# Mixed tokens of the RWKV projections refilled slice by slice behind the preceding path

**Profile.** One profiled execution on the slowest core, in us unless ns is written; L12 is line 12 of the kernel. 1 busy time (PEld: TensorE's weight loads), 2 busy tenths in 40 slices (PEclk: granted clock), 3 DMA queues, 4 the chain that ended last, 5 costly groups with the idle time before them and its releaser, 6 DMA issues.

```text
span 3831.3 us, 76444 instructions
## 1 busy us (share of the span) xinstructions
PE 3480.1 (91%) x33328; PEld 3223.4 (84%) x33328; DVE 1557.9 (41%) x2167; ACT 1286.4 (34%) x2024; POOL 339.0 (9%) x686
## 2 busy tenths in 40 slices
PE   4998999989789989999698599898999989899996
PEld 3997999979549879998488488877999979799996
DVE  1435443231351254433534744455443244354422
ACT  2223443222442244432423322223443222344421
POOL 1000000000121000000001432200000000000000
PEclk9999999999995899999699699999999999899997
DMA  4554223353203342243332000024223343222221
GB/s 156 157 150 157 82 81 96 106 158 105 72 1 117 101 142 82 82 115 96 114 99 60 19 20 15 17 63 138 82 82 95 106 154 106 68 70 82 80 79 47
DMA packets 450247, 350.01 MB, mean 91 GB/s; under 512 B 14652, under 2 KB 417100, under 8 KB 449596
## 3 DMA queue, kind: packets, MB, share of 16 engines
q1 hardware_dynamic: 439776, 308.58, 27.2%
q0 software_dynamic: 9616, 35.34, 2.9%
q10 hardware_dynamic: 608, 2.36, 0.2%
HBM read 333.44 MB, written 12.79 MB: 90 GB/s over the span
## 4 chain that ended last, share of the span: by engine, by line
PE 84%; DVE 8%; issue 3%; DMA 2%; ACT 2%; POOL 1%; POOLq 0%; DVEq 0%; ACTq 0%
PE ps L610 59%; PE ps L950 6%; PE ps L876 3%; PE ps L878 2%; PE ps L877 2%; PE ps L676 2%; DMA raw<-in_ada_w 1%; PE ps L705 1%; DVE XMf L1905 1%; PE ps L738 1%; PE ps L621 1%; PE ps L803 1%; DVE XMl L1909 1%; PE ps L633 1%; PE ps L750 1%
## 5 line engine op out<-in xcount | busy, mean ns | idle before, releaser
L1661 DVE TENSOR_TENSOR SL<-raw,SH 128x1024 fp32r<-128x1024 f32 x408 | 500.5, 1227 | 1539.4 <-ACT SH L1264 1539.4
L1264 ACT ACTIVATE SH<-raw 128x1024 fp32r<-128x1024 f32 x408 | 432.2, 1060 | 1592.5 <-PE ps L610 1353.4
L610 PE MATMUL ps<-Uh,SH 128*128 128x288 f32 x3744 | 806.1, 297 | 1.4 <-DVE GP L2136 1.0
L610 PE MATMUL ps<-Ul,SH 128*128 128x288 f32 x3744 | 801.5, 296 | 0.0
L610 PE MATMUL ps<-Uh,SL 128*128 128x288 f32 x3744 | 801.4, 296 | 0.0
L610 PEld LDWEIGHTS ps<-Uh,SH 128*128 128x128 f32 x3744 | 602.2, 189 | 18.3 <-issue 16.8
L610 PEld LDWEIGHTS ps<-Ul,SH 128*128 128x128 f32 x3744 | 603.2, 189 | 0.0
L610 PEld LDWEIGHTS ps<-Uh,SL 128*128 128x128 f32 x3744 | 603.2, 189 | 0.0
L610 PE MATMUL ps<-Hh,SH 128*128 128x288 f32 x1792 | 390.8, 300 | 2.4 <-DVE Hl L1896 2.4
L610 PE MATMUL ps<-Hl,SH 128*128 128x288 f32 x1792 | 383.9, 296 | 0.0
L610 PE MATMUL ps<-Hh,SL 128*128 128x288 f32 x1792 | 383.9, 296 | 0.0
(11 more groups left out here) (405 smaller groups left out, 4669.2 us busy)
## 6 DMA issues: line engine op xcount, KB each, us to landing
raw<-in_ada_w SPq DMA_DIRECT2D x176, 512.0 KB, 4.4
raw<-in_f_w_gu SPq DMA_DIRECT2D x176, 512.0 KB, 3.7
raw<-in_f_w_down SPq DMA_DIRECT2D x64, 448.0 KB, 3.8
raw<-in_a_w_in SPq DMA_DIRECT2D x48, 512.0 KB, 5.2
raw<-in_f_w_down SPq DMA_DIRECT2D x32, 512.0 KB, 4.1
raw<-in_b_w_qkv SPq DMA_DIRECT2D x24, 512.0 KB, 4.5
raw<-in_r_w_rkv SPq DMA_DIRECT2D x24, 512.0 KB, 4.1
PRE<-in_ada_w SPq DMA_DIRECT2D x4, 2048.0 KB, 25.9
```

The source lines that it names most:

```text
L610: mm = pe.matmul(ps[:, b + h, 0:TH], w, a[:, k, h * TH:(h + 1) * TH], start=on, stop=off)
L1264: copy = lambda out, in_: act.activation(out, in_, ACT.Copy)
L1661: dve.tensor_tensor(SL[:, m.mod(2)], raw[:, n.mod(4)], SH[:, m.mod(2)].bitcast(F32), ALU.subtract)\
```

**Timings so far.**

| what | value |
|---|---|
| time, median of 3 (lowest, highest) | 3830.72 us (3828.28, 3835.18) |
| the profiled execution: time and span | 3831.3 us |
| TensorE matmul busy | 3480.1 us, 91% of the span |
| VectorE busy, ScalarE busy | 1557.9 us (41%), 1286.4 us (34%) |
| share of the chain that ended last: PE, DVE | 84%, 8% |
| chain, DVE `XMf` L1905 and `XMl` L1909 | 1% of the span each |
| mean granted TensorE clock | 0.939 of full speed |
| TensorE waiting for `XMl`, 1845 to 2100 us | 36.4 us in 21 waits, the longest 6.8 us |
| granted clock 1868 to 1880 us (`W2`), 1924 to 1974 us (`KP`) | 0.50, 1.00 |
| last parameter load: issued, landing after | 9.54 us, 12.41 us |
| load of `BB`: issued | 10.54 us |

**Reference program.**

```python
def rwkv7_mixer(u, shift_buf, S0, mu, w_rkv, w0, w1, w2, a0, a1, a2, g1, g2, ...):
    prev = jnp.concatenate([shift_buf[:, None].astype(u.dtype), u[:, :-1]], axis=1)
    xm = u[None] + (prev - u)[None] * mu[:, None, None, :]          # six mixes of the same tokens
    rkv = jnp.einsum('nbtd,nde->nbte', xm[:3], w_rkv)
    wlog = -jax.nn.softplus(-(w0 + jnp.tanh(xm[3] @ w1) @ w2)) - 0.5
    a = jax.nn.sigmoid(a0 + (xm[4] @ a1) @ a2)
    g = jax.nn.sigmoid(xm[5] @ g1) @ g2
    ...

def trunk(...):
    for i in range(DEPTH):          # 4 layers; mixer i % 3: short conv, attention, RWKV-7
        u = rmsnorm(x, prm['norm_g'][i, 0]) * (1 + sc1) + sh1
        ...                         # mixer, then a gated convolutional FFN
```

**Patch.** VectorE's and ScalarE's mixes move one slot earlier in their program orders: the mix of a path is written in the last slot of the path before. Six of the paths read the mix, and TensorE now signals (`xm_free`) after each of the first seven slices of the last tile that reads the old mix; VectorE refills that slice of the buffer when the signal has come, and the eighth slice when the whole tile is done. Where the slot before is `W2` or `A2`, the mix's copies on ScalarE are put one by one between the eight sigmoid evictions. The wait for two small loads at the start (`pages`, `BB`) is put on the semaphore of the parameter loads, so that the first transposes wait for 17 loads, not 15.

```diff
+        PARS = 16 * (len(par_rows(x)) + 2)
-        mask_ready = sem("mask_ready")
+        mask_ready, xm_free = sem("mask_ready"), sem("r_xm_free")
...
+        FREED = KT - 1
+        MUS = [mu for mu, _, _ in LANES if mu is not None]
+        LAST = [c for path, c, j, _, _ in lanes() if LANES[path][0] is not None and j == LANES[path][1] - 1]
+        MIX_AT = {c - 1: n for n, c in enumerate(c for _, c, _, mu, _ in lanes() if mu is not None)}
...  TensorE, project
+                            if c in LAST and k < FREED:
+                                mm.then_inc(xm_free, 1)
                         mm.then_inc(main_used, 1)
...  TensorE, start
-            pe.wait_ge(par_in, 16 * len(par_rows(x)))
+            pe.wait_ge(par_in, PARS)
...  ScalarE, project
-            def mix():
-                for k in range(KT):
-                    n = count["xf"]
-                    act.wait_ge(xf_ready, n + 1)
-                    copy(XMh[:, k, :], XMf[:, k, :]).then_inc(xh_ready, 1)
-                    count["xf"] += 1
+            def mix(k):
+                n = count["xf"]
+                act.wait_ge(xf_ready, n + 1)
+                copy(XMh[:, k, :], XMf[:, k, :]).then_inc(xh_ready, 1)
+                count["xf"] += 1
...
-                    if mu is not None:
-                        mix()
+                    if c == 0 or c in MIX_AT and path not in (W2, A2):
+                        for k in range(KT):
+                            mix(k)
                     if path in (W2, A2):
...                            (sigmoid eviction of tile e)
+                            mix(e)
                         ahead(s, c, None)
...  VectorE, mix and project
-            def mix(mu, g):
+            def mix(mu, g, m0):
                 for k in range(KT + 1):
+                    if g and k < FREED:
+                        dve.wait_ge(xm_free, FREED * (g - 1) + k + 1)
+                    elif g and k == FREED:
+                        dve.wait_ge(main_used, m0 + LAST[g - 1] + 1)
...
-                    if mu is not None:
-                        dve.wait_ge(main_used, s.m0 + c)
-                        mix(mu, g)
-                        g += 1
+                    if c == 0:
+                        mix(MUS[0], 0, s.m0)
+                    if c in MIX_AT:
+                        mix(MUS[MIX_AT[c]], MIX_AT[c], s.m0)
                     ahead(s, c, None)
...  GpSimd, start
-            pool.dma_start(pages[:], ...).then_inc(misc_in, 16)
-            pool.dma_start(BB[:], ...).then_inc(misc_in, 16)
+            pool.dma_start(pages[:], ...).then_inc(par_in, 16)
+            pool.dma_start(BB[:], ...).then_inc(par_in, 16)
```

More of the change, by code:

```diff
@@ L340, in trunk_program @@
         scanned, grown, rescaled, derived = sem("scanned"), sem("grown"), sem("rescaled"), sem("derived")
-        kv_out, misc_in, pages_used = sem("kv_out"), sem("misc_in"), sem("pages_used")
+        kv_out, pages_used = sem("kv_out"), sem("pages_used")
         page_full = [sem(f"page_full{r}") for r in range(4)]
@@ L1824, in attention @@
             def attention(s):
-                dve.wait_ge(misc_in, 32)
+                dve.wait_ge(par_in, PARS)
                 dve.wait_ge(kv_out, 64)
@@ L1923, in project @@
                 dve.wait_ge(xd_ready, KT)
-                g = hd = 0
+                hd = 0
                 for path, c, j, mu, t in lanes():
-                    if mu is not None:
-                        dve.wait_ge(main_used, s.m0 + c)
-                        mix(mu, g)
-                        g += 1
+                    if c == 0:
+                        mix(MUS[0], 0, s.m0)
+                    if c in MIX_AT:
+                        mix(MUS[MIX_AT[c]], MIX_AT[c], s.m0)
                     ahead(s, c, None)
@@ L2211, in _ @@
                 pool.dma_start(par[dst:dst + src.shape[0], :], src).then_inc(par_in, 16)
-            pool.dma_start(pages[:], x["page_table"].rearrange("(o b) j -> o (b j)", o=1)).then_inc(misc_in, 16)
-            pool.dma_start(BB[:], x["b_bias"].broadcast_to([P, NH])).then_inc(misc_in, 16)
+            pool.dma_start(pages[:], x["page_table"].rearrange("(o b) j -> o (b j)", o=1)).then_inc(par_in, 16)
+            pool.dma_start(BB[:], x["b_bias"].broadcast_to([P, NH])).then_inc(par_in, 16)
             def rows(r, n, base, prompt, sample):
@@ L2243, in attention @@
                 count["tr"] += 20
-                pool.wait_ge(misc_in, 32)
+                pool.wait_ge(par_in, PARS)
                 page = [pool.value_load(pages[0:1, n:n + 1], min_val=0, max_val=x["cache_k"].shape[1] - 1)
```

**Effect.** Change in run time: -0.76%.

The kernel after takes 3803.18 us (median of 4 executions, 3797.21 to 3805.05) against 3832.95 us before (4 executions, 3828.28 to 3837.15). The ratio is 0.9924, with a 95% interval of 0.991 to 0.9939: 0.8% faster, 29.8 us by the medians.

What follows compares the result with a forecast made beforehand. TensorE was taken to bound the stage, except at path starts, where it waits for VectorE. Gains at A1, KP, RP, G1 and VP summed to 33 us, less about 0.7 us at the start: 3799 us, between 3793 and 3811.

Steps and rivals of the forecast that it cites:

- A1, forecast 6.8 us: First A1 tile: mix nearly ready under W2, tile takes 8 to 9 us at low clock instead of 15.5; gains 6.8 us.
- KP, forecast 6.8 us: First KP tile: mix nearly ready under A2, tile takes 8 to 9 us at low clock instead of 15.5; gains 6.8 us.
- RP, forecast 6.5 us; G1 and VP, forecast 12.9 us: Changes to these paths: refill runs under the old path's last tile; RP and G1 gain 6.5 us each, VP about 6.4.
- The split of the next weights behind the refill, forecast 1 us each: Second tile's weights at RP, G1, VP: their split stands behind the mix on ScalarE and VectorE, costing another 1 us.
- Slice by slice: Old path's last tile: VectorE starts about 2.2 us in; last slice ready at 13.0 us, wanted at 12.0, 1 us lost.
- The start, where the first products now wait for one more load, forecast 0.7 us lost: Program start: first transposes wait for BB, issued 1 us behind the last parameter; about 0.7 us lost.
- The strongest way to slower: W2 and A2: 1.28 us table loads at every sigmoid/copy switch add 39 us, giving 3837 us; chance of slower 0.02.

**Why the prediction was right, and where its terms were off.**

Forecast were 3799 us, between 3793 and 3811, from a sum of about 32 us; measured were 3803.18 us and 29.8 us. The main cause is the one forecast: VectorE's refill of the mixed tokens (11.55 us at `RP`), during which TensorE waited at five path changes, now runs under products of the path before. The stage of these projections went from 265.51 us to 235.90 us, and TensorE's idle time in it from 39.64 to 15.54 us; with all five refills left out the stage takes 226.98 us and the idle time is 10.79 us. So the change took back 29.61 of the 38.53 us that the refills cost. The forecast had put this cost at some 45 us, 8.6 us or a little more at each change of path: that is what `RP` (8.60 us), `G1` and `VP` (17.96 us together) cost, but `A1` cost 6.99 and `KP` 4.96 us, since without the refill their first tiles begin at the low clock of the low-rank product ahead of them.

The low-rank products `W2` and `A2` do not read the mixed tokens, and the refills of `A1` and `KP` were moved under them. The view by stretch: from the start of `W2` to the end of `A1`, and from there to the end of the first `KP` tile (the stretch in us, its length, busy us and count of PE, PEld, DVE, ACT and POOL, granted TensorE clock, DMA share, GB/s). Before:

```profile
1867.57:1895.07 27.50, 21.68 (x100) 20.72 (x104) 12.87 (x19) 12.76 (x18) 0.00 (x0) 0.58 0.04 11
1895.07:1924.40 29.33, 21.16 (x116) 18.41 (x112) 14.56 (x19) 14.62 (x20) 0.00 (x0) 0.71 0.26 72
```

After:

```profile
1862.64:1883.32 20.68, 20.68 (x100) 20.22 (x104) 13.02 (x19) 11.86 (x19) 0.00 (x0) 0.60 0.04 12
1883.32:1907.76 24.44, 21.72 (x116) 20.02 (x112) 14.76 (x19) 13.72 (x21) 0.00 (x0) 0.65 0.31 87
```

With the refills of `A1` and `KP` alone moved, where the instructions of these two stretches are those of the whole change:

```profile
1865.57:1884.94 19.37, 19.37 (x100) 18.91 (x104) 13.03 (x19) 11.87 (x19) 0.00 (x0) 0.65 0.05 15
1884.94:1908.33 23.39, 20.58 (x116) 18.65 (x112) 14.57 (x19) 13.61 (x20) 0.00 (x0) 0.71 0.33 91
```

- **A1, forecast 6.8 us: right.** It gained 6.82 us (27.50 to 20.68). That the forecast is met to 0.02 us is luck: with `A1` and `KP` alone moved it gained 8.13 us (19.37 us), at a higher granted clock.
- **KP, forecast 6.8 us: right in the mechanism, too large by 1.9 us.** It gained 4.89 us (29.33 to 24.44). The step that failed is that the low clock was counted for the new path's first tile alone: the forecast took 8.7 us for that tile in place of 15.5, and left the low-rank product `A2` ahead of it as it was. Before, `A2` began at the high level (2.4 GHz, products 0.13 us apart, up to 1900.85), took 10.54 us and had a mean granted clock of 0.62; after, it ran at 0.50 (1.2 GHz) from its first product to its last and took 11.89 us, 1.35 us more. The first `KP` tile behind it took 9.36 us at 0.75 in place of 15.60, a gain of 6.24 us. It is not the copies between the sigmoids: with no refill in that place at all the stretch took 24.37 us, at the same clock of 0.65. Nor does the change always put `A2` at the low level: with `A1` and `KP` alone moved, `A2` began at the high level and took 10.96 us, and `KP` gained 5.94 us. So some 1.0 of the 1.9 us goes with the level in the execution that was profiled.
- **RP, forecast 6.5 us; G1 and VP, forecast 12.9 us: right in the mechanism, too large by 0.7 and 0.8 us.** Measured were 5.80 us (28.01 to 22.21) and 12.09 us (49.96 to 37.87). The step that failed is the reading that a refill's last slice is used 10.8 us after its start. The forecast took the product at 1986.95 on the chain before for the last slice's; it waits for the seventh of eight. VectorE's timeline of the kernel before shows the last two subtractions as one line (start us, us):

```profile
1986.13 1.60 DVE L1909 TENSOR_TENSOR XMl<-XMf,XMh 128x576 fp32r<-128x576 f32 x2
```

  They end at 1987.73, 11.55 us after the refill's start at 1976.18. After the change the refill takes the same time (1952.92 to 1964.48), so it and the weight split behind it, on ScalarE and VectorE, come about 0.75 us later than counted. At `RP` two short updates of the modulation (0.16 and 0.23 us on the chain) push the split further.
- **The split of the next weights behind the refill, forecast 1 us each: right in kind.** The second `RP` tile starts when that split ends (1966.04, the product at 1966.17). What the refill and the split still cost together is 2.80 us at `RP` and 5.87 us at `G1` and `VP`: with all refills left out these stretches take 19.41 and 32.00 us.
- **Slice by slice: shown.** With the refills early in the program but waiting for the whole old tile, `RP`, `G1` and `VP` gain 5.3 us; with the slices 17.9 us. With these three alone moved, slices and all, the kernel took 3811.25 us, with `A1` and `KP` alone 3817.86 us, beside 3829.23 us before; the ratios 0.996 and 0.9968 multiply to 0.9928, beside 0.9924 for the whole.
- **The start, where the first products now wait for one more load, forecast 0.7 us lost: 0.42 us** (the first product at 22.09 us before, at 22.51 us after).
- **The strongest way to slower, a table load of 1.28 us at every switch between sigmoid and copy: it did not come.** ScalarE's timeline has none between the sixteen sigmoids and their copies, and the sigmoids keep their pitch of 1.44 us. The Trainium skill says so too: by "ScalarE: Activation LUTs", in its section on table sets, cheap functions such as copy are in every set. The trace agrees, with no load in those 16 pairs.

**What to carry to other kernels.**

When one shared operand buffer is refilled between two products, read two things off the trace: which engine's work ends last at the change of product, and when the old product is through with each slice. A signal after each slice of the last reader lets the refill run under it; placing the refill earlier in the program without the signals gave 5.3 of 17.9 us here. Where the product ahead does not read the buffer, the place alone is enough: under `W2` and `A2` it gave 11.7 us. In each engine's program order, look then at what now stands behind the refill: here it was the split of the next weights, and it became the new, smaller wait.

**What the runs showed of the hardware that was not expected.**

The low-rank products, which use 64 of the 128 rows, ran at the low clock level through 11.89 us of unbroken work after the change (`A2`, TensorE busy in all of it, granted clock 0.50), and `W2` likewise, before and after; TensorE had stood idle for 4.5 us ahead of `W2` and 2.7 us ahead of `A2`, but the tiles with 128 rows right behind them, `A1` (8.83 us, 0.73) and the first of `KP` (9.36 us, 0.75), reached the high level within themselves. Where a low-rank product did begin at the high level, it fell to the low one while at work: `A2` before the change after 2.6 us (1898.26 to 1900.85), and, with `A1` and `KP` alone moved, `W2` after 0.7 us and `A2` after 1.9 us. What decides this no run here tells.

The level at a given place also changes from one execution to the next. With only `A1` and `KP` moved, whose instructions there are those of the whole change, the first products of `W2` ran at the high level and the `A1` tile reached it earlier. The view by stretch, that kernel's `W2` and then most of `A1`; below it the same two of the kernel after:

```profile
1865.30:1878.00 12.70, 12.43 (x52) 12.18 (x53) 11.03 (x16) 10.79 (x17) 0.00 (x0) 0.53 0.10 30
1878.00:1885.00 7.00, 7.00 (x50) 6.76 (x52) 2.27 (x4) 1.42 (x3) 0.00 (x0) 0.88 0.00 0
```

```profile
1862.64:1874.49 11.85, 11.85 (x49) 11.57 (x49) 10.05 (x15) 9.60 (x15) 0.00 (x0) 0.50 0.07 21
1874.49:1883.32 8.83, 8.83 (x53) 8.65 (x56) 2.98 (x5) 2.26 (x4) 0.00 (x0) 0.73 0.00 0
```

From the end of `W1` to the end of the first `KP` tile that kernel took 47.37 us (1860.96 to 1908.33), the kernel after 49.73 us (1858.03 to 1907.76): a difference of 2.4 us. TensorE's busy time for the same products accounts for it (40.07 us against 42.52 us), and it is larger than the error of any term of the forecast.
